# First inputs of a transformer layer as one transfer per k tile, with products issued term by term

## The diff under test

x and the first weights come in one input tensor, one contiguous block per k tile, with rows of 3136 bytes (14 unused floats, 386 of x, 384 of weights). Eight transfers, one per k tile, are issued first; the small tables come behind the first query weights. The warm-up is 9 products instead of 16. The products of a k tile are issued term by term, each behind the part that it needs, but for the last k tile. The turn of v on TensorE and its copy on ScalarE come later in the order, the high part of the third query weights before the sum of v. The first four raw buffers aren't used by the first weights any more, so the transfers into them don't wait.

```diff
-X_PARTS = [(0, 1), (1, 2), (2, 4), (4, 6), (6, 7), (7, 8)]
+NX = 400
+NPRE = NX + len(FIRST) * P
 RAW = 6
 SPLIT = 6
-WARM_START, WARM_LN1 = 16, 5
+WARM_START, WARM_LN1 = 9, 5
...
-        x_raw = new("x_raw", [P, KT, NK])
+        pre = new("pre", [P, KT, NPRE])
+        x_raw, w_pre = pre[:, :, NX - NK:NX], pre[:, :, NX:NPRE]
...
-        v_tmp = new("v_tmp", [P, NK])
+        v_tmp, rdenT = share([("v_tmp", [P, NK], F32)], [("rdenT", [P, TOK], F32)])
...
-            width = len(FIRST) * P if ORDER[u][0] == "e" else HALF
+            width = len(FIRST) * P if u < EARLY - 1 else HALF
             return slice(i * width, (i + 1) * width)
+
+        def early_raw(u, i):
+
+            return w_pre[:, 2 * u + i, :] if u < EARLY - 1 else raw[u % RAW][:, early_part(u, i)]
...
-                if RAW <= u < RAW + EARLY:
-                    sp.wait_ge(early_lo, 2 * (u - RAW + 1))
-                elif u >= RAW:
+                if u == RAW + EARLY - 1:
+                    sp.wait_ge(early_lo, 2 * EARLY)
+                elif u >= RAW + EARLY:
                     sp.wait_ge(*low_done(u - RAW))
                 sp.dma_start(raw[u % RAW][:, :], weights[kind](i)).then_inc(raw_in[u % RAW], 16)
 
-            def load_early(u, first, end):
-                kind, n = ORDER[u]
-                s = slice(early_part(u, first).start, early_part(u, end - 1).stop)
-                sp.dma_start(raw[u][:, s], weights[kind](n)[:, s]).then_inc(early_in[u][first], 16)
-
-            def load_x(first, end):
-                sp.dma_start(x_raw[:, first:end, :], xT[:, first:end, :]).then_inc(x_in[first], 16)
-
-            for i in range(2):
-                load_x(*X_PARTS[i])
-                load_early(0, i, i + 1)
+            for k in range(KT):
+                sp.dma_start(pre[:, k, :], first_in[k]).then_inc(pre_in[k], 16)
+            load(EARLY - 1)
             sp.dma_start(cols[:, C_G1:C_END], columns[:, C_G1:C_END]).then_inc(cols_in, 16)
             sp.dma_start(table[:, T_QS:T_END], tables[:, T_QS:T_END]).then_inc(scale_in, 16)
-            for t in (1, 2):
-                load_x(*X_PARTS[t + 1])
-                load_early(t, 0, 2)
-            load_early(3, 0, 2)
-            load_x(*X_PARTS[4])
-            load_x(*X_PARTS[5])
-            for i in range(2):
-                load_early(4, i, i + 1)
+            load(EARLY)
             sp.dma_start(sink_b[:, :, :].rearrange("p a j -> p (a j)"), sinks[0, :].partition_broadcast(P)).then_inc(sinks_in, 16)
             sp.dma_start(hal[0:HR, :], halo_tables[:, :]).then_inc(hal_in, 16)
-            load(EARLY)
             sp.dma_start(table[:, 0:T_QS], tables[:, 0:T_QS]).then_inc(table_in, 16)
             load(EARLY + 1)
...
+                def product(k, n, a, b, start=False, stop=False):
+                    m = (k % 2 * len(outs) + n) * P
+                    return pe.matmul(outs[n], split[k // 2][a][:, m:m + P], xs[b][:, k, NK - outs[n].shape[-1]:NK],
+                                     start=start, stop=stop, skip_group_check=True)
+
                 for k in range(KT):
-                    w = split[k // 2]
-                    pe.wait_ge(early_lo, k + 1)
-                    pe.wait_ge(x_lo, k + 1)
-                    for n, o in enumerate(outs):
-                        m = (k % 2 * len(outs) + n) * P
-                        last = mm3(o, [w[i][:, m:m + P] for i in range(2)], [xs[i][:, k, NK - o.shape[-1]:NK] for i in range(2)],
-                                   k == 0, k == KT - 1)
-                        if n == len(outs) - 1 and k % 2 == 1:
+                    pe.wait_ge(x_hi, k + 1)
+                    pe.wait_ge(early_hi, k + 1)
+                    if k < KT - 1:
+                        for n in range(len(outs)):
+                            product(k, n, 0, 0, start=k == 0)
+                        pe.wait_ge(x_lo, k + 1)
+                        for n in range(len(outs)):
+                            product(k, n, 0, 1)
+                        pe.wait_ge(early_lo, k + 1)
+                        for n in range(len(outs)):
+                            last = product(k, n, 1, 0)
+                        if k % 2 == 1:
                             last.then_inc(w_used, 1)
-                        elif k == KT - 1:
-                            last.then_inc(early_ps, 1)
+                    else:
+                        pe.wait_ge(x_lo, k + 1)
+                        pe.wait_ge(early_lo, k + 1)
+                        for n in range(len(outs)):
+                            product(k, n, 0, 0)
+                            product(k, n, 0, 1)
+                            last = product(k, n, 1, 0, stop=True)
+                            last.then_inc(*((w_used, 1) if n == len(outs) - 1 else (early_ps, 1)))
...
             for j in range(PAIRS - 1):
                 scores(j)
-                if j == 0:
-                    turn_v()
                 project_q(j + 1, KT // 2, KT)
                 if j + 2 < PAIRS:
                     project_q(j + 2, 0, KT // 2)
@@ -619,6 +621,8 @@
                 if j >= 1:
                     weigh_v(j - 1)
                     turn_rden(j - 1)
+                else:
+                    turn_v()
                 turn_prob(j)
...
             for k in range(KT):
                 x_high(k)
                 high_early(k // 2, k % 2)
-            high_early(EARLY - 1, 0)
+            for i in range(2):
+                high_early(EARLY - 1, i)
             sc.wait_ge(cols_in, 16)
             sc.wait_ge(early_ps, 1)
             sc.activation(ks[0][:, :], bank[B_K][:, 0:NK], ACT.Identity, bias=cols[:, C_BK:C_BK + 1]).then_inc(k_hi, 1)
-            high_early(EARLY - 1, 1)
             q_high(0)
+            high("q", 2)
             sc.wait_ge(*used("e", KT // 2 - 1))
             sc.activation(v_tmp[:, :], bank[B_V][:, 0:NK], ACT.Identity, bias=cols[:, C_BV:C_BV + 1]).then_inc(v_sum, 1)
-            high("q", 2)
-            sc.wait_ge(v_turned, 1)
-            copy(v[:, :, :].rearrange("p t d -> p (t d)"), bank[B_VT][:, 0:HALF - P])
-            copy(v_first[0:HALO, :], bank[B_VT][0:HALO, HALF - P:HALF]).then_inc(v_ok, 1)
             for j in range(PAIRS):
...
                 if j + 1 < PAIRS:
                     q_high(j + 1)
+                    if j == 0:
+                        v_out()
...
-            low_early(EARLY - 1, 0)
+            for i in range(2):
+                low_early(EARLY - 1, i)
...
-            low_early(EARLY - 1, 1)
...
+        x_first = feature_blocks(halo_and_tokens(x, core, NK - TOK)).transpose(1, 0, 2)
+        x_first = np.concatenate([np.zeros((KT, P, NX - NK), np.float32), x_first, first], axis=2)
```

More of the change, by code:

```diff
@@ L90, in lows_before, with build @@
     return sum(low_on_vector(i) == vector for i in range(EARLY, u))
-def build(nc, xT, pT_in, w_first, w_q, w_o, w_ple, w_gate, w_up, w_down, columns, tables, halo_tables, sinks,
+def build(nc, first_in, pT_in, w_q, w_o, w_ple, w_gate, w_up, w_down, columns, tables, halo_tables, sinks,
           ln1_g, ln1_b, gate_b, ln2_g, ln2_b, out):
-    weights = {"e": lambda i: w_first[i], "q": lambda i: w_q[i - 1], "p": lambda i: w_ple[i],
+    weights = {"q": lambda i: w_q[i - 1], "p": lambda i: w_ple[i],
                "o": lambda i: w_o[i], "g": lambda i: w_gate[i], "ug": lambda i: w_up[2 * i],
@@ L158, in build @@
         rden, rden_b = new("rden", [P, 2, TB, KV]), new("rden_b", [P, 2, TB, KV, HD])
-        rdenT = new("rdenT", [P, TOK])
         hprob, hprobT, hprobT_first = new("hprob", [P, KV, HK]), new("hprobT", [P, KV, HR]), new("hprobT_first", [P, KV, HR])
@@ L177, in build @@
         raw_in = [sem(f"raw_in{i}") for i in range(RAW)]
-        early_in = [[sem(f"early_in{u}{i}") for i in range(2)] for u in range(EARLY)]
         early_hi, early_lo, early_ps = sem("early_hi"), sem("early_lo"), sem("early_ps")
         scale_in, conv_in = sem("scale_in"), sem("conv_in")
-        x_in = [sem(f"x_in{i}") for i in range(KT)]
+        pre_in = [sem(f"pre_in{k}") for k in range(KT)]
         cols_in, table_in, sinks_in, hal_in, p_in = (sem("cols_in"), sem("table_in"), sem("sinks_in"), sem("hal_in"),
@@ L677, in high @@
                 u = UNIT[kind, i]
-                sc.wait_ge(raw_in[u % RAW], 16 * (u // RAW + (u % RAW >= EARLY)))
+                sc.wait_ge(raw_in[u % RAW], 16 * (u // RAW + (u % RAW >= EARLY - 1)))
                 if u >= SPLIT:
@@ L683, in x_high @@
             def x_high(k):
-                sc.wait_ge(x_in[max(first for first, _ in X_PARTS if first <= k)], 16)
+                sc.wait_ge(pre_in[k], 16)
                 copy(xh[:, k, :], x_raw[:, k, :]).then_inc(x_hi, 1)
@@ L703, in rden_out, with v_out @@
                 copy(rdenT[:, :], bank[B_PV[j % 2]][:, TOK:2 * TOK]).then_inc(rdenT_ok, 1)
+            def v_out():
+                sc.wait_ge(v_turned, 1)
+                copy(v[:, :, :].rearrange("p t d -> p (t d)"), bank[B_VT][:, 0:HALF - P])
```

(19 more changed lines are left out.)

## The program it belongs to

```python
qkv = x @ w_qkv + b_qkv                       # 1024 -> 1280
q, k, v = jnp.split(qkv, [H * HD, (H + KVH) * HD], axis=-1)
scores = jnp.einsum('bnqkgd,bnskd->bkgnqs', q, kb) * (HD ** -0.5)
logits = jnp.where(valid, scores - slopes * dist, -jnp.inf)   # window of 128, ALiBi
m = jnp.maximum(jnp.max(logits, axis=-1, keepdims=True), sink)
pexp = jnp.exp(logits - m)
probs = pexp / (jnp.sum(pexp, axis=-1, keepdims=True) + jnp.exp(sink - m))
mix = jnp.einsum('bkgnqs,bnskd->bnqkgd', probs, vb).reshape(B, S, H * HD) @ w_o
x = layer_norm(ALPHA * x + mix, ln1_g, ln1_b)
ple = (p @ ple_w) * jax.nn.sigmoid(x @ ple_gate_w + ple_gate_b)
g, u = jnp.split(causal_depthwise_conv(x @ w_up, conv_w, conv_b), 2, axis=-1)
x = layer_norm(ALPHA * x + (gelu(g) * u) @ w_down + ple, ln2_g, ln2_b)
```

## The kernel as it stood

| What | before |
|---|---|
| Time, three runs | 331.19 us median (329.25, 331.19, 353.83) |
| Profiled execution, its own time | 329.62 us |
| Its span (slowest core; all cores) | 327.8 us (325.9 to 327.8) |
| Busy: TensorE matmul, VectorE, ScalarE, GpSimd | 96%, 66%, 55%, 58% |
| Granted TensorE clock over the span, core 4 | 0.99 |
| Start of the high part of x, k tile 0 | 3.79 us |
| Start of the high part of x, k tile 1 | 6.35 us, after 1.51 us of waiting for its transfer |
| TensorE busy from 35 to 45 and from 45 to 60 us | 10.00 of 10.00, 15.00 of 15.00 us |
| DMA from 4 to 8 and from 16 to 20 us | 194 and 341 GB/s |

### Its profile

How to read it: one execution, slowest core, us unless ns; L and a number is a source line. 1 busy time by engine, 2 the same in 40 slices (tenths; PEclk the granted TensorE clock), 3 DMA queues, 4 the chain that set the end, 5 groups by cost and what they waited for, 6 DMA issues and landing times.

```text
span 327.7 us, 5930 instructions; the slowest of 8 cores (325.9 to 327.8 us)
## 1 busy us (share of the span) xinstructions
PE 314.8 (96%) x2245; PEld 288.0 (88%) x2245; DVE 215.8 (66%) x398; ACT 181.6 (55%) x344; POOL 190.6 (58%) x99
## 2 busy tenths in 40 slices
PE   8799999989999999989999999999999999999991
PEld 8798888868999788979999999999999999999981
DVE  2557567657996746476555597688679669644465
ACT  4557886888531635885555555555555555557400
POOL 1006455333962351979997777776666666698800
PEclk9899999999999999999999999999999999999997
DMA  6999721303669096729656665666666677682003
GB/s 170 291 328 281 232 66 64 125 5 115 208 161 285 4 223 235 226 97 230 208 192 193 189 182 171 186 171 178 178 182 180 190 191 195 192 229 93 0 2 128
DMA packets 17052, 55.57 MB, mean 170 GB/s; under 512 B 2288, under 2 KB 3200, under 8 KB 17024
## 3 DMA queue, kind: packets, MB, share of 16 engines
q1 hardware_dynamic: 17024, 55.19, 57.4%
HBM read 54.13 MB, written 1.05 MB: 168 GB/s over the span
## 4 chain that ended last, share of the span: by engine, by line
PE 85%; ACT 4%; DVE 4%; DMA 2%; issue 2%; POOL 1%; SPq 1%; DVEq 1%; ACTq 0%
PE bank L324 26%; PE bank L325 25%; PE bank L326 25%; DMA raw<-w_first 2%; PE bank L381 2%; PE bank L403 2%; PE bank L419 2%; ACT prob L695 1%; DVE w3l L872 1%; POOL w5l L1188 1%; PE bank L538 1%; PE bank L502 1%; PE bank L427 1%; PE bank L519 1%; DVE prob L898 1%
## 5 line engine op out<-in xcount | busy, mean ns | idle before, releaser
L838 ACT ACTIVATE tap<-bank,cols 128x256 f32<-128x256 f32 x44 | 24.9, 565 | 67.8 <-PE bank L326 67.8
L1188 POOL TENSOR_TENSOR w5l<-raw,w5h 128x1024 fp32r<-128x1024 f32 x13 | 39.4, 3027 | 25.7 <-ACT w5h L674 25.6
L1125 DVE SCALAR_TENSOR_TENSOR tap<-bank,cols,tap 128x256 f32<-128x256 f32 x44 | 21.2, 482 | 44.5 <-ACT tap L838 44.0
L1188 POOL TENSOR_TENSOR w1l<-raw,w1h 128x1024 fp32r<-128x1024 f32 x13 | 33.2, 2553 | 25.7 <-ACT w1h L674 25.7
L1188 POOL TENSOR_TENSOR w4l<-raw,w4h 128x1024 fp32r<-128x1024 f32 x13 | 33.2, 2551 | 19.9 <-ACT w4h L674 19.9
L1188 POOL TENSOR_TENSOR w2l<-raw,w2h 128x1024 fp32r<-128x1024 f32 x14 | 41.0, 2926 | 4.1 <-ACT w2h L674 4.1
L324 PE MATMUL bank<-x1h,w5h 128*128 128x258 f32 x88 | 24.9, 283 | 0.0
L325 PE MATMUL bank<-x1l,w5h 128*128 128x258 f32 x88 | 24.8, 282 | 0.0
L872 DVE TENSOR_TENSOR w3l<-raw,w3h 128x1024 fp32r<-128x1024 f32 x10 | 24.8, 2480 | 0.0
L326 PE MATMUL bank<-x1h,w5l 128*128 128x258 f32 x88 | 24.7, 280 | 0.0
L1127 DVE SCALAR_TENSOR_TENSOR bank<-bank,cols,tap 128x256 f32<-128x256 f32 x44 | 21.7, 493 | 3.3
(11 more groups left out here) (337 smaller groups left out, 1090.1 us busy)
## 6 DMA issues: line engine op xcount, KB each, us to landing
raw<-w_up SPq DMA_DIRECT2D x44, 512.0 KB, 5.3
raw<-w_down SPq DMA_DIRECT2D x22, 512.0 KB, 3.7
raw<-w_o SPq DMA_DIRECT2D x8, 512.0 KB, 3.3
raw<-w_gate SPq DMA_DIRECT2D x8, 512.0 KB, 5.6
raw<-w_q SPq DMA_DIRECT2D x6, 512.0 KB, 9.9
raw<-w_first SPq DMA_DIRECT2D x3, 384.0 KB, 8.4
raw<-w_ple SPq DMA_DIRECT2D x2, 512.0 KB, 3.9
g_b<-ln_g SPq DMA_DIRECT2D x2, 512.0 KB, 6.4
```

The lines of the kernel that those rows point to most:

```text
L838: sc.activation(tap[a][:, :], up_bank(kind, f)[:, HALO:NQ], ACT.Identity, scale=cols[:, c + 2:c + 3], bias=cols[:, c + 3:c + 4]).then_inc( ...
L1125: ve.scalar_tensor_tensor(tap[a][:, :], src[:, 1:1 + TOK], cols[:, c + 1:c + 2], tap[a][:, :], ALU.mult, ALU.add)
L1188: gp.tensor_tensor(w[1][:, :], raw[u % RAW][:, :], f32(w[0][:, :]), ALU.subtract).then_inc(w_lo_gp, 1)
```

## Expected

The prediction took the matrix engine as bound by its inputs at the start and nearly full afterwards. From 330.1 us before, 5.3 us saved in the first stage gave 324.8 us, range 322.5 to 328.5.

## Timing with the edit

New time over old: 0.9972, so close to no change.

The changed kernel takes 328.97 us (median of 20 runs, the lowest 328.70) where the kernel before takes 329.71 us (20 runs): ratio 0.9972, interval 0.9960 to 0.9984. That is 0.7 to 0.9 us faster; 5.3 us were forecast.

A forecast was written before the change was run, and what follows sets the result against it.

The forecast's parts named there:

- The first products end at 17.4 us: First stage, eight k tiles: 16.9 us from arrival and from the matrix engine's side, plus 0.5, instead of 22.73.
- the mis-sized arrival: Input transfers at the start: 401 KB per k tile at 285 GB/s, 1.41 us each, eighth tile in near 14.0 us.
- The first tile: First input transfer: twice the bytes in at about 4.5 us, where x alone was in at 3.79 before.
- The clock: First stage before the change: about 1.9 us lost from the mean clock of 0.72 in 12 to 16 us.
- It gives nothing back: Low parts of the third query weights on GpSimd: ready at 21.3 us instead of 27.38, 6 us earlier.
- A full TensorE carries the gain on unchanged: After the first stage: the matrix engine is nearly full, so the 5.3 us saved should reach the end.
- The strongest way to the other side: First stage: waits between tiles drop the clock, score tables come late; 11.4 us lost, 336 us; held unlikely, over 2% slower 0.06.

## Review

### Why the prediction was wrong

The kernel became 0.7 us faster (329.71 to 328.97 us) where 5.3 us were forecast. Main cause: the change does make the first stage 3.3 us shorter and not 5.3, and then it gives 1.6 us back by turning v (its transpose on TensorE and the copy of it on ScalarE) later, and 1.0 us by moving the tiles behind the new, larger input tile by 12,736 bytes, which is 99 times 128 and another 64. Each loss was shown by taking it away (with ScalarE's copy of v moved behind the work that it held up the kernel takes 0.9945 of the time before, with 64 bytes of padding 0.9934, where the whole change has 0.9972) and by putting it alone into the kernel before (1.0058 with the late v, 1.0037 with the tiles moved). A kernel with both taken away was not run.

All marks are means of the 8 cores unless a core is named. "Pair 2" and "pair 3" are the first products with the third and the fourth query weights.

Point by point, in the order of the forecast:

- **The first products end at 17.4 us instead of 22.73, 5.3 us earlier.** The direction was right, the size was not: they end at 18.66 us in the mean of the cores. The prediction read 22.73 us from one core, the slowest (core 4); the mean of the cores before was 21.98. This reading accounts for 0.75 us. The other 1.26 us are the mis-sized arrival: the eighth tile was put at 14.0 us, from 285 GB/s all through, and the split of its x started at 15.3 us. The first tile was in time (4.2 us against 4.5), but the transfers moved only 237 GB/s from 3 to 8 us on core 3 (227 to 267 over the cores). The split of the second tile started 2.4 us behind that of the first (6.61 and 4.19 us) where 1.41 were forecast, and from there to the eighth tile the splits came 1.45 us apart (15.31 us, six steps). So most of the delay stands between the first tile and the second. That the low rate at the start causes the delay is read from these rows; no run tried it.
- **The clock.** Before, on core 4, TensorE idled for 2.06 us and the mean clock was 0.72 from 12 to 16 us and 0.85 from 16 to 20, which is 3.4 us at 1.2 GHz and not at 2.4 and costs 1.7 us; the prediction had 1.9 us for it and named the first stretch alone, which holds 1.1. In the changed kernel TensorE idled for 1.42 us ahead of the second tile on core 3, and the clock stayed at 1.00 on all cores. The prediction counted on that, and for core 4 it was right. But cores 0 and 2 had lost no clock before (1.00 from 8 to 20 us, the six others 0.86). Six times 1.7 us over eight cores is 1.3 us, an estimate of the clock's part in the 3.3 us; the other 2.0 us are left for the earlier start and shorter waits.
- **"It gives nothing back": the next gate comes 6 us earlier, TensorE is nearly full afterwards, so what is saved reaches the end.** This is the step that failed. The gate looked at (what TensorE has to wait for), the low part of the third query weights, was ready at 23.88 us instead of 27.38 on core 4, 3.5 us earlier and not 6: its high part came only at 20.4 us (core 3), behind ScalarE's work on the first keys and queries and without a wait for a transfer. Pair 2 still started 3.2 us earlier. The next one, the low part of the fourth, did not keep up: pair 3 starts only 1.6 us earlier. In the changed kernel TensorE turns v behind the half projection of pair 2. ScalarE, which works in order, waits for it before the exponentials of the sinks and the high part of the fourth weights; VectorE's reciprocal and GpSimd's spreading of it wait for the exponentials; and GpSimd makes the low part of the fourth weights last. TensorE waits 1.2 us for it, and from pair 2 to pair 3 it takes 6.7 us instead of 5.1. With ScalarE's copy of v put behind the exponentials and those weights, it takes 5.4 us, so 1.3 of the 1.6 us come back; with turn and copy both in their old places it is 5.4 us too, with a wait of 0.3 us for the same low part. With the late v alone in the kernel before, it takes 6.7 us. The diff has the late turn of v, and the prediction gave it no price, though the kernel before had the low part of the fourth weights ready at 32.53 us for products at 32.67 (core 4), with 0.1 us of slack.
- **A full TensorE carries the gain on unchanged.** It is full, but its matmuls are not equally long in both kernels. From pair 3 to the end the kernel before takes 295.3 us and the changed one 296.2, at the same clock and with no new wait; with 64 bytes of padding behind the new tile it is 295.4 again, and in the kernel before with nothing but its tiles moved 296.4. Of the loss of 0.9 us between the gate products and the end, the products of the down projection hold 0.5 us (one set of three starts 0.697 us after the last and not 0.690) and those of the up projection 0.4 us.
- **The strongest way to the other side,** a clock that falls for the whole stretch and tables that come late, did not happen: the clock stayed at 1.00, and the only new wait of 1 us or more is the one ahead of pair 3.

The terms together: 5.3 forecast, less 0.75 (one core taken for all), less 1.26 (slower arrival), less 1.7 (from the end of the first stage to pair 3: 0.1 up to pair 2, 1.6 over the late v), less 1.0 (addresses) leave 0.6; the means of the traces differ by 0.63, the measured times by 0.74. The forecast started from 330.1 us for the kernel before, which takes 329.71.

The Trainium skill, "SBUF — State Buffer", section Specifications (TRN2), lists cachelines of 16 bytes, with a penalty for each crossing into a new line. By that figure alone a shift of 64 bytes, four whole lines, would be neutral, an estimate; here such a shift moves the stretch from pair 3 to the end by 0.8 us (296.2 to 295.4), and the measurement decides.

### What to carry to other kernels

When work is taken out at one place, list for each in-order engine what stands behind every operation that moved, and read the slack of the gates after next, not of the next one alone: here the second gate had 0.1 us. When a change alters the size of a tile, keep the addresses of all tiles behind it equal within 128 bytes, or measure the shift by itself, since a loss without any wait looks like noise until the same matmul is compared in both traces. Read marks as means over cores; in the kernel before, the core with the longest span had the latest first stage of all, 0.75 us behind the mean.

### What the runs showed of the hardware

- The place of the tiles in the on-chip memory, within 128 bytes, changes the pace of float32 matmuls by up to 1%. With the first tile behind the input (the split x) at 64 past a multiple of 128, three down products take 0.690 us; with it at 0 past it, 0.697. It held in the three kernels with the first placing and in the five with the other. Which tile is at fault (the activations, the split x1, or one that other engines read and write at the same time) was not tried.
- The length of a wait does not by itself tell whether the clock falls. In the kernel before, the wait ahead of the second pair of k tiles was 1.83 to 2.06 us on six cores, and on each of them TensorE ran at 1.2 GHz for 3.4 us, beginning 0.5 to 1.5 us after work had begun again; on cores 0 and 2 the same wait was longer, 2.39 and 2.65 us, and the clock stayed full. In the changed kernel the longest wait was 1.42 us, and no core lost its clock there.
- From 3 to 8 us of the changed kernel the transfers moved 237 GB/s with the DMA engines 95% busy (core 3; 227 to 267 GB/s over the cores), from 12 to 16 us 312 GB/s at 99%, most of it with the same 3136 byte rows.
